# Hybrid encoder step: the recurrence chain of a mixing block placed one weight unit sooner, and the last two weight sums handed to the next block

## The chip, the cores and the metric

The kernel runs on one core of a Trainium2 chip. The metric is the device time of one execution in microseconds. Before the change three runs gave 2126.72 us at the median (2125.74 to 2132.39).

## The reference, cut to what matters

One layer of a streaming encoder works on 2048 prompt frames and 32 frames of a running stream, with a model width of 1024, all in float32. The mixing sub-layer projects the normalised input to q, k, v (sliding-window attention) and to u and a gate (the recurrent branch). The recurrent branch is:

```python
xc = conv_b + sum(conv_w[j] * upad[:, j:j + t] for j in range(CONV_WIDTH))
r = sigmoid(einsum('bthi,hij->bthj', xh, wa) + ba)      # xh: xc by heads of 64
i = sigmoid(einsum('bthi,hij->bthj', xh, wx) + bx)
log_a = -RG_C * r * softplus(-lam)
a = exp(log_a)
bt = sqrt(-expm1(2.0 * log_a)) * (i * xc)
h = scan(h_t = a_t * h_{t-1} + bt_t)
lru_out = gelu(gate) * h
h_out = x + concat([attn_out, lru_out]) @ w_out
y = h_out + square(relu(rmsnorm(h_out) @ w_up)) @ w_down
```

## The kernel before

The program has two stages. The mixing stage takes the tokens in five blocks: block 0 has 256 prompt tokens and the 32 of the running stream, blocks 1 to 4 have 448 each. Blocks 1 to 3 are the body of a hardware loop, so one code serves all three ("mid"); block 4 is "last". The second stage is the MLP; it needs sums and differences of quarters of w_up and w_down (a Strassen-like scheme), which GpSimd makes during the mixing stage and SyncE writes to `s_raw` in DRAM.

Every engine has one queue that it works through in the written order; semaphores are the only order between engines. In `mix_block` each engine runs over the weight units u = 0 to 13 of the input projection (0 to 3 give u, 4 to 7 the gate, 8 k, 9 v, 10 to 13 q). A float32 product is made of three products of a high and a low part. So for each unit ScalarE makes the high part of the weights two units ahead (`step1(u)` makes `w_hi` of unit u + 2 once the product of unit u is done, L974), VectorE takes the result out (`take_z`, L1401) and makes the low part `w_lo` of unit u + 2 (L1359), and TensorE makes unit u + 2 from both (L1843). Two banks of PSUM alternate, so unit u + 2 also needs that unit u has been taken out.

Into these units the recurrence is written by hand, at fixed values of u on each engine: convolution (DVE L1412, u = 0 to 3), the two gate matmuls (PE L1963, u = 2 to 5), the sigmoids (ACT L1097, u = 2 to 5), the exponentials (L1103, u = 6, 7), tanh (L1110, u = 7, 8), a Newton-like step (DVE L1540 to L1544, u = 7, 8), the square root (ACT L1117, u = 9), the drive (DVE L1549, u = 9, 10), the scan (L1564, u = 10, 11), the GeLU (ACT L1119, u = 10), the product with the gate (DVE L1570, u = 11, 12), the high part of the result (ACT L1139, u = 11, 12) and its low part (DVE L1581, behind u = 13). The chain goes by two halves h of the 512 channels. GpSimd has two products of it: ix by xc (L919), and ix by the drive (L924, `scan_in`), for which the scan waits.

After unit 13 come attention rounds and 16 output halves (`out_half`, two to a weight unit 14 to 21). In the second part of these the next block's input is transposed, its squares are made on ScalarE (L1004) and added up on GpSimd (L864, L868); TensorE sums them over the partitions (L1924, `sum_all1`) at the head of the next block, before its unit 0.

GpSimd makes a block's weight sums in half units v, each of four operations of 128x256 (L899, L901, L903, L905), at places named in `SUM_MADE`. The half units go through three buffers (`xrow` 0 and 1, `third`), v modulo 3; a load (`SUM_LOADS`) and a store (`SUM_STORES`) of a half unit are issued by SyncE at a step n = 2 to 22. At an even n (and at 21) SyncE first waits until `w_lo` has been made n times and then loads the next weights; the sums' loads and stores stand behind that. Block 0 makes 10 half units, a mid block 16, the last 6.

Of the kernel before, what the change touches and what calls it, by code (L numbers as in the profile page):

```python
# [24 lines left out]
F32 = mybir.dt.float32  # L25
# [46 lines left out]
SUM_STORES = {"first": {6: 0, 7: 1, 9: 2, 12: 3, 13: 4, 15: 5, 16: 6, 17: 7, 18: 8, 19: 9},  # L72
              "mid": {5: 0, 6: 1, 7: 2, 9: 3, 10: 4, 11: 5, 13: 6, 15: 7, 16: 8, 17: 9, 18: 10, 19: 11, 20: 12, 21: 13, 22: 14},
              "last": {9: 0, 11: 1, 12: 2, 15: 3, 16: 4, 18: 5}}
# [39 lines left out]
class Block1:  # L114
# [4 lines left out]
    def __init__(self, b, last=False):  # L119
        self.b, self.last = b, last  # L120
        self.first = isinstance(b, int) and b == 0
        self.kind = "first" if self.first else "last" if last else "mid"
        self.buffers = 2 if last else 3
# [18 lines left out]

    def sum_steps(self, j=None):

        first, mid = (range(2 * SUM_UNITS[k]) for k in ("first", "mid"))
        first, mid = (len([v for v in r if j in (None, v % 3)]) for r in (first, mid))
        return self.before(mid, first)
# [54 lines left out]
def build_program(nc, x_prompt, x_sample, cache_k, cache_v, state_conv, state_lru, norm_mix_g, w_in, attn_sinks,  # L202
# [4 lines left out]
    with ctx:  # L207
# [283 lines left out]
        def sum_buffer(blk, v):  # L491

            j = v % blk.buffers
            return xrow[:, j, :] if j < 2 else third[:, :]
# [49 lines left out]
        def _(sp):  # L544
# [60 lines left out]
            def load_sums(blk, v):  # L605

                half, b, (c, r) = v % 2, v % blk.buffers, blk.sum_unit(v // 2)
                for j, (mh, kh) in enumerate(QUARTERS):
                    dst = sum_quarter(blk, v, j)
                    if r < 2:  # L610
                        cols = bass.ds(4 * P * c + P * (2 * r + mh), P)
                        sp.dma_start(dst.rearrange("p (c n) -> p c n", c=2), wup_v[:, 4 * kh + 2 * half:4 * kh + 2 * half + 2, cols])\
                          .then_inc(sums_in[b], 16)
                    else:
                        rows, at = bass.ds(512 * c + 256 * half + P * kh, P), 512 * mh + 256 * (r % 2)
                        sp.dma_start(dst, w_down[0, rows, at:at + 256]).then_inc(sums_in[b], 16)

            def store_sums(blk, v):
                half, (c, r) = v % 2, blk.sum_unit(v // 2)
                rows = bass.ds(4 * P * c + P * (r + 4), P)  # L620
                sp.dma_start(s_raw[rows, :, 256 * half:256 * (half + 1)], sum_buffer(blk, v).rearrange("p (j n) -> p j n", j=4))\
                  .then_inc(sums_out[v % blk.buffers], 16)

            def move_sums(blk, n):
# [5 lines left out]
                if load is not None:  # L630
                    if load >= blk.buffers or not blk.first:
                        sp.wait_ge(sums_out[load % blk.buffers], 16 * blk.sum_steps(load % blk.buffers) + 16 * (load // blk.buffers))
                    load_sums(blk, load)
# [68 lines left out]
            def mix_block(blk):  # L702
# [36 lines left out]
                for half in range(2):  # L739
# [112 lines left out]
        def _(pool):  # L852
# [40 lines left out]
            def sum_step(blk, v):  # L893
# [3 lines left out]
                b, count = v % blk.buffers, v // blk.buffers + 1  # L897
# [14 lines left out]
            def mix_block(blk):  # L912
                n = blk.n
                if blk.last:
                    square_sums()
                make_sums(blk, "start")
# [15 lines left out]
                if blk.last:  # L932
                    return
# [32 lines left out]
        def _(act):  # L966
# [105 lines left out]
            def mix_block(blk):  # L1072
# [4 lines left out]
                for u in range(Z1):  # L1077
# [15 lines left out]
                    if 2 <= u < 6:  # L1093
                        j = u - 2
# [4 lines left out]
                    if u in (6, 7):  # L1099
                        act.wait_ge(sig_done, blk.before(8) + 4 * (u - 6) + 4)  # L1100
                        for j in (2 * (u - 6), 2 * (u - 6) + 1):
# [4 lines left out]
                    if u in (7, 8):  # L1106

                        act.wait_ge(act_chain, chain.base + chain.n)
                        for j in (2 * (u - 7), 2 * (u - 7) + 1):
                            nc.scalar.activation(tiles(rt, n)[:, j, :], tiles(rt, n)[:, j, :], ACT.Tanh,  # L1110
                                                 scale=decay[:, 1, j:j + 1]).then_inc(tanh_done, 1)
                    if u == 9:
                        if blk.last:
                            deviation2(0)
                        for h in range(2):
                            act.wait_ge(newton, blk.before(2) + h + 1)
                            nc.scalar.activation(pair(rt, n, h), pair(rt, n, h), ACT.Sqrt, scale=4.0).then_inc(sqrt_done, 1)  # L1117
                    if u == 10:
# [17 lines left out]
                    if u in (11, 12):  # L1136
                        h = u - 11
# [213 lines left out]
        def _(dve):  # L1351
# [161 lines left out]
            def mix_block(blk):  # L1513
# [5 lines left out]
                for u in range(Z1):  # L1519
# [15 lines left out]
                    if u in (7, 8):  # L1535
                        h = u - 7
# [8 lines left out]
                    if u in (9, 10):  # L1545
                        h = u - 9
# [7 lines left out]
                    if u in (10, 11):  # L1554
                        h = u - 10
# [11 lines left out]
                    if u in (11, 12):  # L1567
                        h = u - 11
# [10 lines left out]
                for h in range(2):  # L1579
                    dve.wait_ge(lru_hi, blk.before(2) + h + 1)  # L1580
                    nc.vector.tensor_tensor(mix_lo[:, 4 + 2 * h:6 + 2 * h, 0:n], tiles(rt, n)[:, 2 * h:2 * h + 2, :],  # L1581
                                            mix_hi.bitcast(F32)[:, 4 + 2 * h:6 + 2 * h, 0:n], ALU.subtract).then_inc(lru_lo, 1)
# [254 lines left out]
        def _(pe):  # L1837
# [88 lines left out]
            def mix_block(blk):  # L1926
# [5 lines left out]
                for u in range(Z1):  # L1932
# [20 lines left out]
                    if 2 <= u < 6:  # L1953
                        j = u - 2
# [209 lines left out]
```

## Time and profile before

| | us |
|---|---|
| median of three runs | 2126.72 |
| profiled execution, its own time | 2129.67 |
| its span | 2127.9 |
| mixing stage, block 0 | 0 to about 149 |
| block 1 | about 149 to 293 |
| block 2 | about 293 to 446 |
| block 3 | about 446 to 596 |
| block 4 | about 596 to 765 |
| MLP stage | about 765 to the end |
| TensorE busy over the span | 1981.0 (93%) |
| VectorE busy | 1527.5 (72%) |
| ScalarE busy | 1011.6 (48%) |
| GpSimd busy | 438.9 (21%) |

A row of a timeline has the start, the duration, the engine, the line, the operation, its output and inputs, and in brackets the idle time of the engine before it with what ended that. L12 is line 12 of the kernel before. PE is TensorE, DVE VectorE, ACT ScalarE, POOL GpSimd, SPq the queue of SyncE.

### The profile page before, as it was taken

The page shows a single profiled execution, that of the slowest core. Times are in us where ns is not written, and L with a number is a line of the kernel's source. Part 1 is how long each engine was busy: PE and PEld are TensorE (multiplying, and loading weights), DVE is VectorE, ACT ScalarE, POOL GpSimd, SP SyncE. Part 2 cuts the span into 40 slices and gives each one's busy share as a digit, 9 for nine tenths or more (in the row PEclk, how much of TensorE's full clock was granted, in tenths as well). Part 3 has the DMA queues.
Part 4 walks back from the last instruction along what each step waited for, and adds up shares of the span by engine and source line. Part 5 has one row for each costly group of instructions (what it writes and reads, how often), then busy time and mean ns, then how long its engine had stood idle before and what let it go on. Part 6 is the DMA issues. An engine that isn't in the chain of part 4 may idle for free.

```text
span 2127.9 us, 34242 instructions
## 1 busy us (share of the span) xinstructions
PE 1981.0 (93%) x11669; PEld 1876.5 (88%) x11669; DVE 1527.5 (72%) x2183; ACT 1011.6 (48%) x1967; POOL 438.9 (21%) x405
## 2 busy tenths in 40 slices
PE   6789889889988889999999989999999989999997
PEld 6778778678777679999999889999999889999997
DVE  7757866777688788878887866666766856666666
ACT  5555545554644455554555544443334523333333
POOL 3536655566568100100000011000000000000000
PEclk9989999999999899999999999999999999999999
DMA  6756677676665589988999988768878767777774
GB/s 179 225 173 217 177 232 220 182 222 216 197 214 176 144 300 304 319 294 282 348 341 291 304 263 244 237 206 255 271 232 270 238 212 217 216 216 217 217 217 128
DMA packets 396816, 500.91 MB, mean 235 GB/s; under 512 B 27776, under 2 KB 301728, under 8 KB 396672
## 3 DMA queue, kind: packets, MB, share of 16 engines
q1 hardware_dynamic: 394784, 493.38, 74.9%
q0 software_dynamic: 1888, 5.67, 0.8%
q8 instruction: 83, 1.36, 0.3%
q14 instruction: 61, 0.50, 0.1%
HBM read 375.36 MB, written 123.68 MB: 235 GB/s over the span
## 4 chain that ended last, share of the span: by engine, by line
PE 67%; DVE 11%; issue 8%; POOL 7%; DMA 3%; ACT 3%; SPq 1%; POOLq 0%; DVEq 0%; ACTq 0%
PE results L2059 19%; PE tail L2059 14%; PE scores_a L2059 14%; PE results L1843 10%; PE aux L2059 8%; DVE w_lo L1359 2%; PE aux L1963 1%; POOL prob L930 1%; DVE hn_lo L1500 1%; DMA out<-yout 1%; POOL xrow L899 1%; DMA s_scratch<-w_hi 1%; POOL xrow L903 1%; POOL xrow L901 1%; POOL third L901 1%
## 5 line engine op out<-in xcount | busy, mean ns | idle before, releaser
L1038 ACT ACTIVATE w_hi<-w_raw 128x512 fp32r<-128x512 f32 (+1 forms) x360 | 240.8, 690 | 379.8 <-PE results L2059 165.3
L1510 DVE TENSOR_TENSOR w_lo<-w_raw,w_hi 128x512 fp32r<-128x512 f32 (+1 forms) x360 | 275.5, 779 | 49.0 <-ACT w_hi L1038 48.6
L1843 PE MATMUL results<-xg_hi,w_hi 128*128 128x448 f32 (+1 forms) x560 | 215.7, 385 | 27.1 <-DVE w_lo L1359 20.9
L1843 PE MATMUL results<-xg_lo,w_hi 128*128 128x448 f32 (+1 forms) x560 | 203.0, 363 | 0.0
L1843 PE MATMUL results<-xg_hi,w_lo 128*128 128x448 f32 (+1 forms) x560 | 202.7, 362 | 0.0
L2059 PE MATMUL results<-hn_hi,w_hi 128*128 128x348 f32 x576 | 187.4, 325 | 10.9 <-DVE x L1756 5.0
L974 ACT ACTIVATE w_hi<-raw 128x1024 fp32r<-128x1024 f32 x110 | 116.4, 1058 | 162.6 <-PE results L1843 158.9
L1359 DVE TENSOR_TENSOR w_lo<-raw,w_hi 128x1024 fp32r<-128x1024 f32 x110 | 155.3, 1412 | 49.4 <-ACT w_hi L974 49.3
L2059 PE MATMUL results<-hn_hi,w_lo 128*128 128x348 f32 x576 | 185.8, 323 | 0.0
L2059 PE MATMUL results<-hn_lo,w_hi 128*128 128x348 f32 x576 | 185.6, 322 | 0.0
L2059 PE MATMUL scores_a<-hn_hi,w_hi 128*128 128x348 f32 x480 | 156.1, 325 | 2.2 <-DVE x L1756 1.8
L2059 PE MATMUL scores_a<-hn_hi,w_lo 128*128 128x348 f32 x480 | 155.1, 323 | 0.0
L2059 PE MATMUL scores_a<-hn_lo,w_hi 128*128 128x348 f32 x480 | 154.7, 322 | 0.0
L1843 PEld LDWEIGHTS results<-xg_hi,w_hi 128*128 128x128 f32 x560 | 110.1, 197 | 44.3 <-issue 23.0
L950 POOL DMA_DIRECT2D out<-yout x12 | 6.4, 541 | 652.6 <-DVE yout L1676 652.6
L1723 DVE TENSOR_TENSOR hcur<-tail,hcur 128x696 f32<-128x696 f32 x96 | 84.7, 882 | 70.8 <-PE tail L2059 70.7
L2059 PE MATMUL aux<-hid_hi,w_hi 128*128 128x348 f32 x384 | 124.9, 325 | 11.0 <-DVE hid_lo L1691 7.1
L1843 PE MATMUL results<-mix_hi,w_hi 128*128 128x448 f32 (+1 forms) x320 | 123.2, 385 | 11.3 <-DVE hacc L1454 7.8
L2059 PE MATMUL results<-hid_hi,w_hi 128*128 128x348 f32 x384 | 124.9, 325 | 7.3 <-issue 5.5
L2059 PE MATMUL tail<-hid_hi,w_hi 128*128 128x348 f32 x384 | 123.4, 321 | 2.1 <-DVE hcur L1723 2.1
L2059 PE MATMUL results<-hid_lo,w_hi 128*128 128x348 f32 x384 | 124.5, 324 | 0.0
L2059 PE MATMUL results<-hid_hi,w_lo 128*128 128x348 f32 x384 | 124.0, 323 | 0.0
(274 smaller groups left out, 5669.3 us busy)
## 6 DMA issues: line engine op xcount, KB each, us to landing
w_lo<-s_scratch SPq DMA_DIRECT2D x128, 512.0 KB, 4.4
w_hi<-s_scratch SPq DMA_DIRECT2D x256, 256.0 KB, 3.6
w_raw<-in_w_up SPq DMA_DIRECT2D x144, 256.0 KB, 4.5
w_raw<-in_w_down SPq DMA_DIRECT2D x144, 256.0 KB, 4.4
raw<-in_w_in SPq DMA_DIRECT2D x70, 512.0 KB, 5.1
w_raw<-s_raw SPq DMA_DIRECT2D x64, 512.0 KB, 5.5
s_scratch<-w_lo SPq DMA_DIRECT2D x64, 512.0 KB, 5.9
s_scratch<-w_hi SPq DMA_DIRECT2D x128, 256.0 KB, 6.1
```

Of the source, the lines that this page charges most:

```text
L899: nc.gpsimd.tensor_tensor(s1, s3, s1, ALU.add).then_inc(sums_done, 1)
L901: nc.gpsimd.tensor_tensor(s3, s2, s3, ALU.subtract).then_inc(sums_done, 1)
L903: nc.gpsimd.tensor_tensor(s2, s1, s2, ALU.subtract).then_inc(sums_done, 1)
L930: nc.gpsimd.tensor_tensor(prob[m, r % 2, :, :nk], prob[m, r % 2, :, :nk], share, ALU.mult).then_inc(probs_done, 1)
L974: nc.scalar.activation(like_unit1(w_hi[n % 2], n % U1), raw_unit1(n % U1), ACT.Copy).then_inc(w_hi_done, 1)
L1038: nc.scalar.activation(ring(w2_hi, u, ks[0], len(ks)), raw_slots(u, ks[0], len(ks)), ACT.Copy)\
L1359: nc.vector.tensor_tensor(like_unit1(w_lo[n % 2], m), raw_unit1(m), like_unit1(w_hi[n % 2].bitcast(F32), m), ALU.subtract).then_inc(w_lo_d ...
L1500: nc.vector.tensor_tensor(hn_lo[:, k, :, :], hn_source(k), hn_hi.bitcast(F32)[:, k, :, :], ALU.subtract)\
L1510: nc.vector.tensor_tensor(w2_lo[u.s][:, PHYS[ks[0]]:PHYS[ks[0]] + len(ks), :], raw_slots(u, ks[0], len(ks)), ring(w2_hi.bitcast(F32), u, k ...
L1723: nc.vector.tensor_tensor(x, bank2(u, k), x, ALU.add).then_inc(acc_done, 1)
L1843: last = nc.tensor.matmul(out, wt, x(kx), start=(start and i == 0 and part == 0), stop=(stop and i == len(ks) - 1 and part == 2))
L2059: last = nc.tensor.matmul(out, w, x, start=start and part == 0, stop=stop and part == 2, skip_group_check=True)
```

## The change

On ScalarE, VectorE and TensorE every step of the recurrence from the gate matmuls on stands one unit earlier. The low part of the recurrent result moves from behind unit 13 into units 12 and 13. The last two half units of blocks 0 to 3 (called -2 and -1 there) are made by GpSimd at the begin of the next block, ahead of its half units 0 and 1, in place of rounds 1 and 2 (block 0) or between the additions of squares (mid blocks). Buffers, loads and stores are renumbered for that; in a mid block half unit 1 is loaded at n = 4 (3 before), 2 at 5 (4 before), 15 at 20 and 14 at 22; in block 0 half unit 8 is loaded at n = 18, ahead of the next block's input.

```diff
-SUM_LOADS = {"first": {2: 0, 3: 1, 5: 2, 8: 3, 9: 4, 11: 5, 13: 6, 15: 7, 16: 8, 17: 9},
-             "mid": {2: 0, 3: 1, 4: 2, 6: 3, 7: 4, 8: 5, 10: 6, 11: 7, 12: 8, 14: 9, 16: 10, 17: 11, 18: 12, 19: 13, 20: 14, 21: 15},
+SUM_LOADS = {"first": {2: 0, 3: 1, 5: 2, 8: 3, 9: 4, 11: 5, 14: 6, 16: 7, 18: 8, 20: 9},
+             "mid": {2: 0, 4: 1, 5: 2, 6: 3, 7: 4, 8: 5, 10: 6, 11: 7, 12: 8, 14: 9, 16: 10, 17: 11, 18: 12, 19: 13, 20: 15, 22: 14},
              "last": {6: 0, 7: 1, 10: 2, 12: 3, 13: 4, 16: 5}}
...
-SUM_MADE = {"first": {"start": (0, 1), "ix0": (2,), "ix1": (3, 4), "scan": (5, 6), 0: (7,), 1: (8,), 2: (9,)},
-            "mid": {"start": (0, 1, 2), "ix0": (3, 4), "ix1": (5, 6), "scan": (7, 8), 0: (9,), 2: (10,), 3: (11,), 5: (12,), 6: (13,),
-                    "squares2": (14,), "squares5": (15,)},
-            "last": {"ix0": (0,), "ix1": (1, 2), "scan": (3, 4), 2: (5,)}}
+SUM_MADE = {"first": {"start": (0, 1), "ix0": (2,), "ix1": (3, 4), "scan": (5, 6), 1: (7,)},
+            "mid": {"start": (-2, -1, 0, 1), "ix0": (2, 3, 4), "ix1": (5, 6), "scan": (7, 8), 0: (9,), 2: (10,), 3: (11,),
+                    5: (12,), 6: (13,)},
+            "last": {"start": (-2, -1), "ix0": (0,), "ix1": (1, 2), "scan": (3, 4), 2: (5,)}}
...
+    def buffer(self, v):
+        if self.last:
+            return v % 2
+        return v - 14 if v >= 14 else (v + (1 if self.first else 2)) % 3
...
@@ SyncE, after the first half of the output's store
-                    if blk.kind == "mid" and half == 0:
-                        sp.wait_ge(sums_done, 4 * blk.sum_steps() + 64)
-                        store_sums(blk, 15)
@@ GpSimd
+                make_sums(blk, "start")
                 if blk.last:
                     square_sums()
-                make_sums(blk, "start")
...
-                for c in range(1, KT):
-                    add_square(blk.next(), c)
-                    make_sums(blk, f"squares{c}")
+                if not blk.last:
+                    sum_squares(blk.next())
@@ ScalarE (each body as before, with the unit's number one lower)
-                    if 2 <= u < 6:        # sigmoids
+                    if 1 <= u < 5:
-                    if u in (6, 7):       # exponentials
+                    if u in (5, 6):
-                    if u in (7, 8):       # tanh
+                    if u in (6, 7):
+                    if u == 8:            # square roots, then in u == 9 the GeLU
...
-                    if u in (11, 12):     # high part of the result
+                    if u in (10, 11):
@@ VectorE
-                    if u in (7, 8):       # Newton step
+                    if u in (6, 7):
-                    if u in (9, 10):      # drive
+                    if u in (8, 9):
-                    if u in (10, 11):     # scan
+                    if u in (9, 10):
-                    if u in (11, 12):     # product with the gate
+                    if u in (10, 11):
...
-                for h in range(2):
-                    dve.wait_ge(lru_hi, blk.before(2) + h + 1)
-                    nc.vector.tensor_tensor(mix_lo[:, 4 + 2 * h:6 + 2 * h, 0:n], tiles(rt, n)[:, 2 * h:2 * h + 2, :],
+                    if u in (12, 13):
+                        h = u - 12
+                        dve.wait_ge(lru_hi, blk.before(2) + h + 1)
+                        nc.vector.tensor_tensor(mix_lo[:, 4 + 2 * h:6 + 2 * h, 0:n], tiles(rt, n)[:, 2 * h:2 * h + 2, :],
@@ TensorE
-                    if 2 <= u < 6:        # gate matmuls, wait for the convolution
-                        j = u - 2
+                    if 1 <= u < 5:
+                        j = u - 1
                         pe.wait_ge(conv_done, blk.before(4) + j + 1)
```

## Rows read from the trace of the kernel before

**Rows 1.** TensorE's costliest groups to 765 us: busy, mean ns | idle before, releasers.
```profile
L1843 PE MATMUL results<-xg_hi,w_hi 128*128 128x448 f32 (+1 forms) x560 | 215.7, 385 | 27.1 <-DVE w_lo L1359 20.9 <-DVE xg_lo L1369 6.2
...
L1872 PE MATMUL scores_a<-kT,qT 64*128 64x128 f32 (+2 forms) x152 | 15.9, 320 | 14.9 <-DVE qT L1401 14.9
...
L1924 PE MATMUL aux<-sumsq,ones 128*128 128x448 f32 (+1 forms) x10 | 7.2, 818 | 17.2 <-POOL sumsq L868 17.2
```

**Rows 2.** Timeline of TensorE at the heads of blocks 2, 3 and 4.
```profile
298.93 1.86 PE L1924 MATMUL aux<-sumsq,ones 128*128 128x448 f32 x2 [5.74 <-POOL sumsq L868]
...
452.03 1.86 PE L1924 MATMUL aux<-sumsq,ones 128*128 128x448 f32 x2 [5.75 <-POOL sumsq L868]
...
602.10 1.86 PE L1924 MATMUL aux<-sumsq,ones 128*128 128x448 f32 x2 [5.75 <-POOL sumsq L868]
```

**Rows 3.** Timeline of GpSimd at the end of block 2.
```profile
441.15 3.63 POOL L868 TENSOR_TENSOR sumsq<-sumsq,sq 128x448 f32<-128x448 f32 x3
444.73 0.76 POOL L899 TENSOR_TENSOR xrow<-xrow 128x256 f32<-128x256 f32 x1
...
449.00 2.97 POOL L868 TENSOR_TENSOR sumsq<-sumsq,sq 128x448 f32<-128x448 f32 x2
```

**Rows 4.** Chain that ended last: start, duration; block 0's last output halves, a gate pair, unit 6.
```profile
144.38 4.95 PE results L1843 x24
...
177.84 1.50 PE aux L1963 x4
...
185.79 19.84 PE results L1843 x96
...
338.39 9.92 PE results L1843 x48
...
489.66 9.73 PE results L1843 x48
...
640.32 9.92 PE results L1843 x48
```

**Rows 5.** Stretch behind block 3's head: busy by engine (count), PEclk the granted clock.
```profile
452.00:455.00 3.00, 2.97 (x6) 2.04 (x7) 3.00 (x6) 0.63 (x1) 0.00 (x0) 0.50 0.63 225
```

**Rows 6.** Timeline of VectorE at the heads of blocks 1, 2 and 3.
```profile
158.14 2.12 DVE L1412 SCALAR_TENSOR_TENSOR xc<-uT,vec,xc 128x448 f32<-128x448 f32 x3
...
310.00 3.32 DVE L1412 SCALAR_TENSOR_TENSOR xc<-uT,vec,xc 128x448 f32<-128x448 f32 x3
...
447.31 3.67 DVE L1369 SCALAR_TENSOR_TENSOR xg_lo<-xT,vec,xg_hi 128x448 fp32r<-128x448 f32 x3
...
453.10 1.87 DVE L1369 SCALAR_TENSOR_TENSOR xg_lo<-xT,vec,xg_hi 128x448 fp32r<-128x448 f32 x3
```

**Rows 7.** Timeline of VectorE in block 2, units 7 and 10.
```profile
349.43 1.63 DVE L1359 TENSOR_TENSOR w_lo<-raw,w_hi 128x1024 fp32r<-128x1024 f32 x1 [0.47 <-ACT w_hi L974]
...
370.01 4.38 DVE L1564 TENSOR_TENSOR_SCAN xc<-av,carry,ix 128x448 f32<-128x448 f32 x2
```

**Rows 8.** Timeline of GpSimd in block 2, half unit 6 and the product for the scan.
```profile
360.09 0.74 POOL L899 TENSOR_TENSOR xrow<-xrow 128x256 f32<-128x256 f32 x1 [10.11 <-DMA xrow<-in_w_up]
...
365.09 2.13 POOL L924 TENSOR_TENSOR ix<-ix,rt 128x896 f32<-128x896 f32 x1
```

**Rows 9.** Timeline of TensorE in block 2: the first output half.
```profile
387.34 0.74 PE L1843 MATMUL results<-mix_hi,w_hi 128*128 128x448 f32 x1 [0.17 <-DVE mix_lo L1581]
```

**Rows 10.** Timeline of block 0: VectorE's first convolution; TensorE's unit 2.
```profile
31.63 3.95 DVE L1412 SCALAR_TENSOR_TENSOR xc<-uT,vec,xc 128x256 f32<-128x256 f32 x6
...
31.81 0.57 PE L1843 MATMUL results<-xg_hi,w_hi 128*128 128x288 f32 x1 [2.80 <-DVE w_lo L1359]
```

**Rows 11.** Timeline of block 0's end: one half unit's load; TensorE's first transposes.
```profile
95.50 2.57 SPq L612 DMA_DIRECT2D third<-in_w_up  x4
...
122.35 0.99 PE L1859 MATMUL aux<-ident,xc 112*128 112x112 f32 x8 [1.53 <-DMA xc<-in_x_prompt]
```

**Rows 12.** Timeline of GpSimd in block 4, half unit 2.
```profile
663.75 0.74 POOL L899 TENSOR_TENSOR xrow<-xrow 128x256 f32<-128x256 f32 x1 [0.87 <-DMA xrow<-in_w_down]
```

More of the change, by code:

```diff
@@ L122, in __init__ @@
         self.kind = "first" if self.first else "last" if last else "mid"
-        self.buffers = 2 if last else 3
         self.n = FIRST + SAMPLE if self.first else B1
@@ L141, in before, with steps_before @@
         return (each if in_first is None else in_first) + (self.b - 1) * each
+    def buffer(self, v):
+        if self.last:
+            return v % 2
+        return v - 14 if v >= 14 else (v + (1 if self.first else 2)) % 3
+    def steps_before(self, v):
+        return len([w for w in range(v) if self.buffer(w) == self.buffer(v)]) if v >= 0 else -1
     def sum_steps(self, j=None):
-        first, mid = (range(2 * SUM_UNITS[k]) for k in ("first", "mid"))
-        first, mid = (len([v for v in r if j in (None, v % 3)]) for r in (first, mid))
+        first, mid = (Block1(0), Block1(1))
+        first, mid = (len([v for v in range(2 * SUM_UNITS[blk.kind]) if j in (None, blk.buffer(v))]) for blk in (first, mid))
         return self.before(mid, first)
@@ L605, in load_sums @@
             def load_sums(blk, v):
-                half, b, (c, r) = v % 2, v % blk.buffers, blk.sum_unit(v // 2)
+                half, b, (c, r) = v % 2, blk.buffer(v), blk.sum_unit(v // 2)
                 for j, (mh, kh) in enumerate(QUARTERS):
@@ L630, in move_sums @@
                 if load is not None:
-                    if load >= blk.buffers or not blk.first:
-                        sp.wait_ge(sums_out[load % blk.buffers], 16 * blk.sum_steps(load % blk.buffers) + 16 * (load // blk.buffers))
+                    b, used = blk.buffer(load), blk.steps_before(load)
+                    if used or not blk.first:
+                        sp.wait_ge(sums_out[b], 16 * blk.sum_steps(b) + 16 * used)
                     load_sums(blk, load)
@@ L1098, in mix_block @@
                                                  bias=vec[:, at + j:at + j + 1]).then_inc(sig_done, 1)
-                    if u in (6, 7):
-                        act.wait_ge(sig_done, blk.before(8) + 4 * (u - 6) + 4)
-                        for j in (2 * (u - 6), 2 * (u - 6) + 1):
+                    if u in (5, 6):
+                        act.wait_ge(sig_done, blk.before(8) + 4 * (u - 5) + 4)
+                        for j in (2 * (u - 5), 2 * (u - 5) + 1):
                             nc.scalar.activation(tiles(av, n)[:, j, :], tiles(rt, n)[:, j, :], ACT.Exp,
@@ L1105, in mix_block @@
                             chain.n += 1
-                    if u in (7, 8):
+                    if u in (6, 7):
                         act.wait_ge(act_chain, chain.base + chain.n)
-                        for j in (2 * (u - 7), 2 * (u - 7) + 1):
+                        for j in (2 * (u - 6), 2 * (u - 6) + 1):
                             nc.scalar.activation(tiles(rt, n)[:, j, :], tiles(rt, n)[:, j, :], ACT.Tanh,
                                                  scale=decay[:, 1, j:j + 1]).then_inc(tanh_done, 1)
+                    if u == 8:
+                        for h in range(2):
+                            act.wait_ge(newton, blk.before(2) + h + 1)
+                            nc.scalar.activation(pair(rt, n, h), pair(rt, n, h), ACT.Sqrt, scale=4.0).then_inc(sqrt_done, 1)
                     if u == 9:
@@ L1578, in mix_block @@
                             nc.vector.tensor_copy(state[:, 24:28], carry[:, :]).then_inc(state_set, 1)
[L1579 to L1582 removed]
+                    if u in (12, 13):
+                        h = u - 12
+                        dve.wait_ge(lru_hi, blk.before(2) + h + 1)
+                        nc.vector.tensor_tensor(mix_lo[:, 4 + 2 * h:6 + 2 * h, 0:n], tiles(rt, n)[:, 2 * h:2 * h + 2, :],
+                                                mix_hi.bitcast(F32)[:, 4 + 2 * h:6 + 2 * h, 0:n], ALU.subtract).then_inc(lru_lo, 1)
                 bound(blk, 0)
```

29 lines of the change are left out of this document (12 added, 17 removed).

## The prediction

> **What bounds the kernel now.** I read the page's slices of the span first: TensorE is busy nearly throughout the MLP stage, and its gaps lie in the first 765 us, the mixing stage, the only one that the change touches. The groups of instructions for that stretch then say what TensorE waits for there [rows 1]: 20.9 us for weight low parts, 14.9 for q, both made by VectorE, and 17.2 for the sum of squares made by GpSimd. The timeline puts these 17.2 at three heads, 5.74, 5.75 and 5.75 us before blocks 2, 3 and 4 [rows 2]. On GpSimd's own timeline the additions of squares are cut in two by half units of weight sums [rows 3]: the second one runs from 444.73 to 449.00, 4.27 us, and the next additions start only behind it. The idle time costs more than itself: in the stretch behind it TensorE was granted 0.50, its lower level of 1.2 GHz [rows 5].
>
> I measure each head from the end of the last output half to the start of unit 6. With the starts and idle times [rows 2] and the starts of unit 6 [rows 4] that is 338.39 - 293.19 = 45.2, 489.66 - 446.28 = 43.4 and 640.32 - 596.35 = 44.0. Block 1, whose squares have no half units between them, takes 185.79 - 149.33 = 36.5 (149.33 is 144.38 + 4.95).
>
> **Part A, the half units leave the squares (heads of blocks 2, 3, 4).** Two half units, about 8.5 us, go from between the additions. The seven additions are then some 1.2 us each (3.63 for three [rows 3]) and end before the last output half does, so the whole 5.75 goes. What is late next is VectorE: the last weight low part, three low parts of x, the reciprocal, unit 0 taken out, and the first convolution. In block 1, where VectorE had GpSimd out of its way, the first convolution ended at 160.26 (158.14 + 2.12 [rows 6]), 10.9 behind the last output half. Now the two moved half units lie just there. Three low parts of x took 3.67 beside GpSimd and 1.87 alone; a convolution took 3.32 and 2.12 [rows 6]. So I add 1.8 and 1.2: the first convolution ends 13.9 after the last output half. The gate matmuls, one unit sooner, now wait for just that convolution behind unit 1. From there four gate pairs (1.50) and four units (19.84 for four [rows 4]) make 25.8, and unit 6 starts at 39.7. The gains are 5.5, 3.7 and 4.3, together 13.5. The stall before the gates, some 3 us, can lower the clock; at the lower level a stretch of 3 us does half its work [rows 5], so it costs between 0 and 1.5 each; I take 1.0. Part A: 10.5 us gained. Bounds: 22.5 if VectorE is not slowed at all (unit 6 at 36.7), 9.0 with the clock at its worst.
>
> On this slowing the Trainium skill (SBUF — State Buffer, Who interferes with whom) goes further than the row: a VectorE instruction with two SBUF inputs and a GpSimd instruction that reads SBUF shut each other out for a whole instruction. By that a low part of x (0.62 alone in the row) could wait out a whole GpSimd operation (0.76 [rows 3]) and take about 1.4 instead of the 1.22 that the row shows; each head would be some 0.4 later, and the sum 1.6 worse over four heads.
>
> **Part B, the head of block 1.** It had no half units between its squares and nothing to win. The two of block 0 now run beside its low parts: 1.8 more. Half unit 0 comes later, so the convolution itself keeps its 2.12. Unit 6 starts at 10.9 + 1.8 + 25.8 = 38.5 instead of 36.5: 2.0 lost. Bounds: 0.2 (no slowing) and 3.2 (the convolution slowed too).
>
> **Part C, block 0.** Its first convolution ends at 31.63 + 3.95 = 35.58, while unit 2 already started at 31.81 [rows 10]. Now the gates stand between unit 1 and unit 2 and wait for that convolution; with a gate pair of about 1 us (1.50 by 288 to 448 columns) unit 2 starts at 36.6, 4.8 later. The pair that stood behind unit 2 comes back: 3.8 lost. With 1.0 for the order of the chain (part D) I take 4.8; bounds 1.0, if the later stalls on VectorE swallow the delay, and 6. At this block's end the load of half unit 8, 2.57 us of issue, now stands on SyncE's queue ahead of the next block's input, where only a store stood; TensorE already waited 1.53 for that input [rows 11], so nothing covers it: 2.0 lost, bounds 0 and 2.57.
>
> **Part D, the chain one unit sooner (blocks 1 to 3).** The Newton step starts about a unit (19.84 / 4 = 5.0) sooner on VectorE, into time in which it waits for TensorE. But the scan needs GpSimd's product, and that stands behind half unit 6. Its load is issued behind `w_lo` of unit 9, which ended at 351.06 [rows 7]; GpSimd got it at 360.09 after waiting 10.11, worked 5.0, and the product ran to 367.22 [rows 8]: 16.2 behind `w_lo`. The scan started at 370.01, 19.0 behind it [rows 7]. GpSimd's other two half units move into its idle head of the block, but this load keeps its place. So the scan comes only 2.8 sooner, less about 0.8 because `w_lo` of unit 9 now stands behind the first Newton step: 2.0. On VectorE the scan is written one unit earlier, so one more take-out and one more `w_lo` (1.63 [rows 7]), together about 2.2, come behind it, and `w_hi` of unit 13, which used to be free, now waits on ScalarE behind the high part of the result: about 1.4 more. The first output half was 17.3 behind the scan (387.34 [rows 9] less 370.01) and is now 20.9 behind it: 1.6 later against TensorE's units. TensorE's waits move ahead of units 12 and 13, and the one at the output halves shrinks; I give 0.6 back. 1.0 lost in each of three blocks: 3.0. Bounds for one block: 2.0 gained, if the product is ready when the drive is, and 3.0 lost.
>
> **Part E, block 4.** The same, with half unit 2, whose load GpSimd also waits for, at 663.75 [rows 12], and with the reciprocals for the MLP's input now ahead of the low parts of the result. I take 3.0 lost of the 4.3 won at its head; bounds 0 and 4.3. The MLP stage is only shifted.
>
> **Sum.** 10.5 - 2.0 - 4.8 - 2.0 - 3.0 - 3.0 = -4.3: 4.3 us slower. The profiled execution took 2129.67 (span 2127.9 and 1.8 around it), so 2134.0 for its like; the median of the runs is 2.95 lower, so 2131.0 against 2126.72.
>
> **The rivals.**
> *Faster.* GpSimd's half units do not hinder VectorE at the heads: the first convolution ends at 10.9, part A is 22.5 and part B 0.2. All else the same, the sum is 22.5 - 0.2 - 12.8 = 9.5 gained: 2117. For it speaks that half unit -2 may be loaded so late that the low parts are done; against it the doubling [rows 6]. It decides from the point where the first convolution ends within 11 us of the last output half.
> *Slower.* The gates of units 2, 3 and 4 wait too. A convolution must end within a unit and a gate pair (6.5 us) of the previous unit's end; a take-out, a `w_lo` and a slowed convolution need about that much. At 0.8 us for each of three gate pairs in four blocks it costs 9.6 more: 2140.6. For it speaks the 3.32 [rows 6], against it that GpSimd often waits for loads in these units.
> *The wait at the heads stays.* The change does not do what it says if the squares themselves, which ScalarE makes between weight parts, are as late as the half units made them; then part A is 0 and the time 2126.7 + 14.8 = 2141.5. Against it: ScalarE's later squares wait for additions.
>
> **How the numbers follow.** Forecast 0.52, faster 0.22, slower 0.18, heads unchanged 0.08. The forecast's own range is 2125 to 2137. A measurement of this kernel tells a change from none at about 0.3%, 6.4 us. The forecast gives 0.03 to faster, 0.33 to no change and 0.16 to slower; the faster rival 0.15 and 0.07; the two slower ones 0.21 to slower and 0.05 to no change. That makes 0.18, 0.45 and 0.37. The range reaches to the rivals' own times, 2117 to 2142, which leaves about a tenth on either side.
>
> **What would show it.** Right: the heads of blocks 2 to 4 without a wait for GpSimd, and a new wait of the gate matmuls L1963 for the convolution at every block's unit 1; the product L924 still behind a half unit that waited for its load, with VectorE idle before the scan; TensorE waiting before units 12 and 13; in block 0 unit 2 near 36.6 and a longer wait for the next input. Wrong: heads near 36.5 in blocks 2 to 4, no idle time on VectorE before the scan, or the first output half more than 2 us nearer to unit 6 than its 48.9 in block 2.

## The result, and the profile after

| | before | after |
|---|---|---|
| median of six runs | 2129.20 | 2139.23 |
| lowest to highest | 2125.74 to 2132.39 | 2135.59 to 2144.19 |
| profiled execution (span) | 2129.67 (2127.9) | 2144.19 (2142.3) |
| end of the last output half in the mixing stage | 759.60 | 768.30 |

The change makes the kernel slower: the ratio of after to before is 1.0045, 95% interval 1.0029 to 1.006, so about 10 us, where 4.3 us slower was forecast (2131.0 in 2117 to 2142). The measured 2139.2 lies in that range but beyond the forecast's own 2125 to 2137.

The profiled execution of after is the longest of its six. 8.7 of its 14.5 us lie in the mixing stage; the other 5.8 lie behind it, in code that the change does not touch. From the last output half to the end of the span before took 1368.3, after 1374.0, and the ten kernels below, with the same code there, 1367.4 to 1372.2. So I read the mixing stage alone for the mechanism, and medians for the time.

TensorE's costliest groups of after to 765 us (as [rows 1]):

```profile
L1848 PE MATMUL results<-xg_hi,w_hi 128*128 128x448 f32 (+1 forms) x560 | 219.7, 392 | 41.3 <-DVE w_lo L1363 32.6 <-DVE xg_lo L1373 8.4
...
L1968 PE MATMUL aux<-xc,gate_w 128*128 128x448 f32 (+1 forms) x80 | 35.9, 576 | 21.8 <-DVE xc L1416 15.6 <-issue 6.1
...
L1877 PE MATMUL scores_a<-kT,qT 64*128 64x128 f32 (+2 forms) x152 | 15.0, 305 | 4.4 <-DVE qT L1405 4.2
...
L1929 PE MATMUL aux<-sumsq,ones 128*128 128x448 f32 (+1 forms) x10 | 4.8, 567 | 0.0
```

The wait for the squares is gone (17.2 to 0.0) and that for q fell (14.9 to 4.4). In their place stand 21.8 before the gate matmuls (1.5 before the change) and 32.6 instead of 20.9 for weight low parts: 27.7 us of waits went and 32.0 came, so the next question is where each lies. TensorE at the heads, as [rows 2], and the gate matmuls that now wait there:

```profile
163.57 1.77 PE L1968 MATMUL aux<-xc,gate_w 128*128 128x448 f32 x4 [1.47 <-DVE xc L1416]
...
183.70 1.77 PE L1968 MATMUL aux<-xc,gate_w 128*128 128x448 f32 x4 [0.78 <-DVE xc L1416]
...
301.23 0.91 PE L1929 MATMUL aux<-sumsq,ones 128*128 128x448 f32 x2
314.78 1.77 PE L1968 MATMUL aux<-xc,gate_w 128*128 128x448 f32 x4 [1.73 <-DVE xc L1416]
335.03 1.77 PE L1968 MATMUL aux<-xc,gate_w 128*128 128x448 f32 x4 [0.72 <-DVE xc L1416]
...
465.88 2.58 PE L1968 MATMUL aux<-xc,gate_w 128*128 128x448 f32 x4 [1.87 <-DVE xc L1416]
...
618.35 3.35 PE L1968 MATMUL aux<-xc,gate_w 128*128 128x448 f32 x4 [4.28 <-DVE xc L1416]
635.99 2.04 PE L1968 MATMUL aux<-xc,gate_w 128*128 128x448 f32 x4 [2.08 <-DVE xc L1416]
```

The middle of block 2, GpSimd, VectorE and TensorE in turn (as [rows 7 to 9]):

```profile
364.77 0.90 POOL L906 TENSOR_TENSOR third<-third 128x256 f32<-128x256 f32 x1 [7.19 <-DMA third<-in_w_up]
...
369.06 4.17 POOL L931 TENSOR_TENSOR ix<-ix,rt 128x896 f32<-128x896 f32 x2
```

```profile
371.29 4.36 DVE L1568 TENSOR_TENSOR_SCAN xc<-av,carry,ix 128x448 f32<-128x448 f32 x2 [3.60 <-POOL ix L931]
```

```profile
378.18 0.74 PE L1848 MATMUL results<-xg_hi,w_hi 128*128 128x448 f32 x1 [5.76 <-DVE w_lo L1363]
385.86 0.47 PE L1848 MATMUL results<-xg_hi,w_hi 128*128 128x448 f32 x1 [1.05 <-DVE w_lo L1363]
392.37 0.47 PE L1848 MATMUL results<-mix_hi,w_hi 128*128 128x448 f32 x1
```

The product L931 stands behind a half unit that waited 7.19 for its load; VectorE stood idle 3.60 before the scan; TensorE waits before units 12 and 13.

Each block cut at the same points in both traces: the previous output's end, the start of unit 6 (taken, as in [rows 4], where the matmul ahead of it ends), the start of the first output half, and the output's end. Gains are positive:

| us | head, before | after | gain | unit 6 to first output half, before | after | gain | output halves' gain | whole block's gain |
|---|---|---|---|---|---|---|---|---|
| block 1 | 36.5 | 40.2 | -3.7 | 48.8 | 52.3 | -3.6 | -0.1 | -7.4 |
| block 2 | 45.2 | 40.3 | +4.9 | 49.0 | 50.7 | -1.8 | -1.2 | +1.9 |
| block 3 | 43.4 | 40.9 | +2.4 | 48.4 | 50.6 | -2.2 | -0.1 | +0.1 |
| block 4 | 44.0 | 48.1 | -4.1 | 55.9 | 53.7 | +2.2 | -0.7 | -2.5 |

With block 0 (end at 149.33 before, 150.15 after: -0.8) that is the 8.7 of the trace.

### The profile page after: what moved, and what is told of

It reads as the page before. It is cut to its first block, busy times and chain, and to the rows that moved or that the text cites. A ratio compares the mean times of both kernels' runs of the same rounds, so it can differ in the third digit from the quotient of the medians.

```text
span 2142.3 us, 34272 instructions
## 1 busy us (share of the span) xinstructions
PE 1987.5 (93%) x11669; PEld 1876.5 (88%) x11669; DVE 1529.3 (71%) x2183; ACT 1012.6 (47%) x1967; POOL 443.4 (21%) x405
## 3 DMA queue, kind: packets, MB, share of 16 engines
q8 instruction: 83, 1.36, 0.3%
## 4 chain that ended last, share of the span: by engine, by line
PE 59%; issue 13%; POOL 12%; DVE 8%; DMA 4%; ACT 2%; SPq 1%; POOLq 0%; DVEq 0%; ACTq 0%
PE results L2064 19%; PE tail L2064 14%; PE scores_a L2064 14%; PE aux L2064 8%; PE results L1848 3%; POOL xrow L906 2%; POOL xrow L908 2%; POOL xrow L910 2%; DMA out<-hid_y 1%; POOL prob L937 1%; DVE hn_lo L1504 1%; DMA s_scratch<-w_hi 1%; POOL xrow L912 1%; DVE w_lo L1363 1%; POOL sumsq L875 1%
## 5 line engine op out<-in xcount | busy, mean ns | idle before, releaser
L1848 PE MATMUL results<-xg_hi,w_hi 128*128 128x448 f32 (+1 forms) x560 | 219.7, 392 | 41.3 <-DVE w_lo L1363 32.6
L1363 DVE TENSOR_TENSOR w_lo<-raw,w_hi 128x1024 fp32r<-128x1024 f32 x110 | 150.0, 1364 | 44.4 <-ACT w_hi L978 44.4
L1848 PE MATMUL results<-mix_hi,w_hi 128*128 128x448 f32 (+1 forms) x320 | 120.7, 377 | 12.2 <-DVE hacc L1458 11.5
L2064 PE MATMUL aux<-hid_lo,w_hi 128*128 128x348 f32 x384 | 124.3, 324 | 0.0
L2064 PE MATMUL aux<-hid_hi,w_lo 128*128 128x348 f32 x384 | 124.3, 324 | 0.0
```

The source lines that it names most:

```text
L1363: nc.vector.tensor_tensor(like_unit1(w_lo[n % 2], m), raw_unit1(m), like_unit1(w_hi[n % 2].bitcast(F32), m), ALU.subtract).then_inc(w_lo_d ...
L1848: last = nc.tensor.matmul(out, wt, x(kx), start=(start and i == 0 and part == 0), stop=(stop and i == len(ks) - 1 and part == 2))
L2064: last = nc.tensor.matmul(out, w, x, start=start and part == 0, stop=stop and part == 2, skip_group_check=True)
```

## The experiments

Each time is a median of 5 to 12 runs beside the kernel before on the same chip, where that gave 2128.3 to 2131.2; the ratio is to that kernel (1.0045 for the change). The last column and all rows are from one execution of each kernel.

| kernel | median | ratio, 95% interval | last output half ends |
|---|---|---|---|
| sums part alone | 2114.51 | 0.9921 (0.9898 to 0.9945) | 746.5 |
| chain part alone | 2146.70 | 1.0077 (1.0055 to 1.0098) | 777.1 |
| product ahead of half units | 2125.98 | 0.9986 (0.9972 to 0.9999) | 756.8 |
| gates behind units 2 to 5 | 2121.02 | 0.9961 (0.9948 to 0.9974) | 746.8 |
| both mends | 2113.29 | 0.9916 (0.9897 to 0.9935) | 740.7 |
| small half units at the heads | 2125.83 | 0.9977 (0.9962 to 0.9992) | 757.2 |
| small squares in block 4 | 2135.13 | 1.0020 (1.0005 to 1.0034) | 762.9 |
| sums alone, last product ahead | 2110.66 | 0.9903 (0.9884 to 0.9921) | 745.6 |
| change, late reciprocals | 2142.31 | 1.0055 (1.0037 to 1.0074) | 770.6 |
| sums alone, both | 2112.94 | 0.9920 (0.9900 to 0.9939) | 742.0 |

**The two halves of the change, alone.** The first kernel has the change's SUM tables, buffers, loads and GpSimd order with the chain of before; the second has the chain's hunks with the sums of before.

```diff
@@ sums part alone, against the change: the whole chain as before, of which
-                    if 1 <= u < 5:
-                        j = u - 1
+                    if 2 <= u < 6:
+                        j = u - 2
...
@@ chain part alone, against the change: the tables and GpSimd's order as before, of which
-                if not blk.last:
-                    sum_squares(blk.next())
+                for c in range(1, KT):
+                    add_square(blk.next(), c)
+                    make_sums(blk, f"squares{c}")
```

> The weight sums moved as in the change, the recurrence chain where it was before. Theory (the sums part is what wins, at the heads of blocks 2 to 4; the chain part is what loses): TensorE's wait for GpSimd's squares at these heads (5.75 us each) is gone and no gate matmul waits for a convolution, since the gates stand behind unit 2; unit 6 starts about 38 us after the last output half in blocks 2 to 4 instead of 45, 43 and 44, the middle of each block as before; 18 gained, less 2 for low parts slowed in block 1 and 2 in block 0: about 2115 against 2129. Rival (the half units beside VectorE at the heads cost as much as the wait they replace): heads at 41 to 43, time within 5 us of 2129.

> The recurrence chain one unit sooner as in the change, the weight sums where they were before. Theory (the chain part loses on its own): the 5.75 us waits at the heads stay; the gate matmuls wait behind unit 1 for the convolution (some 3 us more in block 0, about 1 us in the others); the scan waits for GpSimd's product, which stands behind half unit 6 and its load, so TensorE waits about 5 us before unit 12 instead of 3 and the first output half comes 2 to 3 us later in blocks 1 to 3: 2129 plus 10 to 14, about 2141. Rival (a sooner chain wins and the half units at the heads take it back): 2129 or less.

Both theories held: 2114.5 for the 2115 expected, and 17 us lost by the chain part, somewhat more than the 10 to 14 expected. Sums alone, block 2's head: no wait for squares, and a first convolution as slow as in the change that no gate waits for, because the gates stand a unit later. VectorE, then TensorE:

```profile
304.57 2.84 DVE L1416 SCALAR_TENSOR_TENSOR xc<-uT,vec,xc 128x448 f32<-128x448 f32 x3
```

```profile
294.15 0.91 PE L1928 MATMUL aux<-sumsq,ones 128*128 128x448 f32 x2
310.40 1.67 PE L1967 MATMUL aux<-xc,gate_w 128*128 128x448 f32 x4
```

The last gate pair ended 36.8 to 37.5 us after the last output half in all of blocks 1 to 4. In the chain part alone, block 2, TensorE, VectorE, TensorE:

```profile
307.93 1.86 PE L1925 MATMUL aux<-sumsq,ones 128*128 128x448 f32 x2 [5.73 <-POOL sumsq L868]
320.70 1.77 PE L1964 MATMUL aux<-xc,gate_w 128*128 128x448 f32 x4 [0.47 <-DVE xc L1412]
```

```profile
376.69 4.36 DVE L1564 TENSOR_TENSOR_SCAN xc<-av,carry,ix 128x448 f32<-128x448 f32 x2 [4.41 <-POOL ix L924]
```

```profile
383.59 0.74 PE L1844 MATMUL results<-xg_hi,w_hi 128*128 128x448 f32 x1 [5.94 <-DVE w_lo L1359]
```

The parts do not add. By ratio, each known to about 0.2%, they make -0.79% and +0.77%, and together +0.45% where their sum is nothing. The gate wait of 0.47 here is 1.73 in the change: half units -2 and -1 now lie ahead of a convolution that the chain part has made urgent.

**The wait before unit 12.**

```diff
-SUM_MADE = {"first": {"start": (0, 1), "ix0": (2,), "ix1": (3, 4), "scan": (5, 6), 1: (7,)},
-            "mid": {"start": (-2, -1, 0, 1), "ix0": (2, 3, 4), "ix1": (5, 6), "scan": (7, 8), 0: (9,), 2: (10,), 3: (11,),
+SUM_MADE = {"first": {"start": (0, 1), "ix0": (2,), "scan": (3, 4, 5, 6), 1: (7,)},
+            "mid": {"start": (-2, -1, 0, 1), "ix0": (2, 3, 4), "ix1": (5,), "scan": (6, 7, 8), 0: (9,), 2: (10,), 3: (11,),
                     5: (12,), 6: (13,)},
-            "last": {"start": (-2, -1), "ix0": (0,), "ix1": (1, 2), "scan": (3, 4), 2: (5,)}}
+            "last": {"start": (-2, -1), "ix0": (0,), "ix1": (1,), "scan": (2, 3, 4), 2: (5,)}}
```

> The changed kernel with the half units that stand on GpSimd's queue ahead of the scan's product put behind it: half unit 6 in blocks 1 to 3, half unit 2 in block 4, half units 3 and 4 in block 0. Theory (the scan waits for the product only because the product is queued behind a half unit whose load is late): VectorE's idle time before the scan (3.6 to 5.2 us in blocks 1 to 3) goes to under 1, TensorE's wait before unit 12 falls from 5.5 to 6.4 us to about 2, and the time falls by about 3 us a block, 12 in all: 2127 against 2139. Rival (the order on VectorE and ScalarE, a low part behind the scan and a high part behind the result, sets the end anyway): the wait before unit 12 moves to units 12 and 13 or the output halves, time within 3 us of 2139.

13 us came back by the medians, 12 were expected. Block 2, GpSimd, VectorE, TensorE:

```profile
359.36 2.50 POOL L931 TENSOR_TENSOR ix<-ix,rt 128x896 f32<-128x896 f32 x1 [5.85 <-DVE rt L1553]
```

```profile
364.64 4.38 DVE L1568 TENSOR_TENSOR_SCAN xc<-av,carry,ix 128x448 f32<-128x448 f32 x2
```

```profile
371.56 0.46 PE L1848 MATMUL results<-xg_hi,w_hi 128*128 128x448 f32 x1 [2.36 <-DVE w_lo L1363]
379.25 0.47 PE L1848 MATMUL results<-xg_hi,w_hi 128*128 128x448 f32 x1 [2.58 <-DVE w_lo L1363]
```

GpSimd now waits for VectorE's drive, not the reverse, and the scan starts without idle time. Part of the wait before unit 12 turned into one before unit 13 (1.05 to 2.58), the rival's point. The theory's 3 us a block do not all arrive, though. Between unit 6 and the first output half blocks 1 to 3 gained 3.6, 1.5 and 1.9, but their output halves took 2.0, 0.2 and 1.8 longer (the granted clock there was 1.00 in blocks 1 and 3 of the change and is 0.97 here). Of the 11.5 us by which the mixing stage is shorter in the trace, 5.7 lie in block 4's head, whose code this edit leaves alone. So the wait's cause is shown, and its price is not.

**The gates.** The gate matmuls and sigmoids go back; nothing else does.

```diff
@@ ScalarE and TensorE, on the changed kernel
-                    if 1 <= u < 5:
-                        j = u - 1
+                    if 2 <= u < 6:
+                        j = u - 2
```

> The changed kernel with the gate matmuls and their sigmoids back behind units 2 to 5, the rest of the chain (exponentials, Newton steps, scan, output) still one unit sooner. Theory (the gates behind unit 1 wait for a convolution that VectorE has just begun, and that is lost outright): no gate matmul waits for a convolution any more; 3 us back in block 0, 2 to 2.5 each in blocks 1 to 3, up to 6 in block 4, since the exponentials start behind the last sigmoid at about the same time: 12 gained, 2127 against 2139. Rival (TensorE would wait for VectorE a little later anyway, at the low weight parts): the waits turn up before units 9 to 12 and the time stays within 4 us of 2139.

18 us, more than the 12 expected: no gate matmul waits for a convolution in any block (TensorE's only gate waits are 1.77 in block 0, for ScalarE), and the last gate pair stands 36.9 to 37.5 behind the last output half in blocks 1 to 4, as with the sums alone. In block 2, where the change waited 1.73:

```profile
309.12 1.67 PE L1968 MATMUL aux<-xc,gate_w 128*128 128x448 f32 x4
```

**Both mends.** The two diffs above together.

> The changed kernel with both mends: the gate matmuls and sigmoids back behind units 2 to 5, and the half units that stood ahead of the scan's product put behind it. Theory (the two losses lie in different places and add up): the gate mend gave 18 and the product mend 13, so 2139 - 31 = 2108, below the 2114.5 of the sums part alone, and the sooner chain would then be worth 6. Rival (with the product in time the middle of a block is set by VectorE's own order, the low parts of units 12 and 13 behind the scans, however soon the chain begins): from the last gate matmul to the first output half takes 48 to 50 us as in the kernel with the sums part alone (48.4), and the time is 2113 to 2117.

Here my theory fell and the rival held: 2113.3, no better than the sums alone. Block 2's scan starts 27.2 us behind the last gate pair (328.02), 4 us sooner than with the sums alone (362.26 - 331.15 = 31.1). The first output half is then 21.6 behind the scan, against 17.3:

```profile
355.17 4.38 DVE L1568 TENSOR_TENSOR_SCAN xc<-av,carry,ix 128x448 f32<-128x448 f32 x2
```

```profile
362.08 0.46 PE L1848 MATMUL results<-xg_hi,w_hi 128*128 128x448 f32 x1 [2.48 <-DVE w_lo L1363]
369.76 0.47 PE L1848 MATMUL results<-xg_hi,w_hi 128*128 128x448 f32 x1 [1.00 <-DVE w_lo L1363]
376.79 0.47 PE L1848 MATMUL results<-mix_hi,w_hi 128*128 128x448 f32 x1
```

What the chain wins ahead of the scan it gives back behind it, so the sooner chain is worth nothing that these runs can tell. That the extra low parts and take-outs on VectorE are the whole of it was not tried by moving them.

**What slows the convolutions.** Two kernels leave work out: GpSimd's additions of half units -2 and -1 in blocks 1 to 4, and its squares for the MLP's first input in block 4, all but the first, are cut to 8 columns.

```diff
-                s1, s2, s3, s4 = (sum_quarter(blk, v, j) for j in range(4))
+                s1, s2, s3, s4 = (sum_quarter(blk, v, j)[:, 0:8] if v < 0 else sum_quarter(blk, v, j) for j in range(4))
```

```diff
-                        nc.gpsimd.tensor_tensor(sq_tile(), x, x, ALU.mult).then_inc(hq_sq, 1)
+                        nc.gpsimd.tensor_tensor(sq_tile()[:, 0:8], x[:, 0:8], x[:, 0:8], ALU.mult).then_inc(hq_sq, 1)
...
-                        nc.gpsimd.tensor_tensor(sums_flat(), sums_flat(), sq_tile(), ALU.add).then_inc(hq_sum, 1)
+                        nc.gpsimd.tensor_tensor(sums_flat()[:, 0:8], sums_flat()[:, 0:8], sq_tile()[:, 0:8], ALU.add).then_inc(hq_sum, 1)
```

> The changed kernel; GpSimd's four additions of each of the two moved half units (those at the beginning of blocks 1 to 4) work on 8 of 256 columns, so their sums are left out; loads, stores and semaphores stay. Theory (these half units lie beside VectorE's low parts and slow them): three low parts of x fall from 3.31 us to below 2, the first convolution ends about 11.5 us after the last output half instead of 13.3, the gate matmuls' wait at unit 1 (1.5 to 1.9 in blocks 1 to 3) goes, and 1.5 to 2 us a head, some 6 to 7 in all, come back: about 2133 against 2139. Rival (VectorE's order alone makes the convolution late): the first convolution stays at 13 and the time within 3 us of 2139.

> The changed kernel; in block 4 GpSimd's products and additions for the squares of the MLP's first input work on 8 columns behind the first one, so that sum is left out. Theory (block 4's head is late because these operations with two inputs lie beside the convolutions that the gate matmuls now wait for): convolutions there take 2.1 to 3.3 us instead of 5.4, the two waits of 4.28 and 2.08 us fall to about 1.5 together, and unit 6 of block 4 starts some 40.5 us after the last output half instead of 48.2; 5 to 7 us gained, about 2133. Rival (the convolutions are late for VectorE's own order or for the reciprocal): the waits stay within 1 us of what they were, time about 2139.

Block 2's head on VectorE in the changed kernel, then with small half units, VectorE and TensorE:

```profile
303.85 3.31 DVE L1373 SCALAR_TENSOR_TENSOR xg_lo<-xT,vec,xg_hi 128x448 fp32r<-128x448 f32 x3
...
311.83 2.83 DVE L1416 SCALAR_TENSOR_TENSOR xc<-uT,vec,xc 128x448 f32<-128x448 f32 x3
```

```profile
306.35 1.87 DVE L1373 SCALAR_TENSOR_TENSOR xg_lo<-xT,vec,xg_hi 128x448 fp32r<-128x448 f32 x3
...
312.89 2.12 DVE L1416 SCALAR_TENSOR_TENSOR xc<-uT,vec,xc 128x448 f32<-128x448 f32 x3
```

```profile
315.14 1.77 PE L1968 MATMUL aux<-xc,gate_w 128*128 128x448 f32 x4 [0.58 <-DVE xc L1416]
```

Low parts and convolution run at their undisturbed times, and the first gates start 11.06 us behind the last output half in blocks 1 to 3 instead of 13.3 to 13.4. The time fell by 13, twice the expectation: the last gate pair comes 1.9, 2.0 and 2.9 sooner in blocks 1 to 3 and 8.1 in block 4. Of these 8.1 up to 5.7 need not be the edit's: with the product ahead the last gate pair of block 4 came 5.7 sooner too, and there that head's code is unchanged.

Block 4, VectorE, in the changed kernel and with small squares:

```profile
612.85 5.44 DVE L1416 SCALAR_TENSOR_TENSOR xc<-uT,vec,xc 128x448 f32<-128x448 f32 x3
...
630.46 5.48 DVE L1416 SCALAR_TENSOR_TENSOR xc<-uT,vec,xc 128x448 f32<-128x448 f32 x3
```

```profile
615.10 3.09 DVE L1416 SCALAR_TENSOR_TENSOR xc<-uT,vec,xc 128x448 f32<-128x448 f32 x3
...
628.86 2.12 DVE L1416 SCALAR_TENSOR_TENSOR xc<-uT,vec,xc 128x448 f32<-128x448 f32 x3
```

The two gate waits (4.28 and 2.08) became one of 1.92, which stands beside the first square, left whole, and the last gate pair ends 36.1 behind the last output half instead of 43.2. The median gained 4 rather than these 7. The 4.28 is one execution's: with the same code at that head, the kernel with the product ahead had three waits of 1.91, 1.44 and 1.36, the one with late reciprocals two of 2.89 and 2.60.

**Block 4's end.**

```diff
-                    if blk.last and u >= 12:
-                        inverse(0, u - 12)
...
+                    if blk.last and r in (1, 2):
+                        inverse(0, r - 1)
```

The last line of the table as in "the wait before unit 12" goes onto the sums part alone in the first of three kernels, this diff onto the change in the second, and both onto the sums part alone in the third.

> The sums part alone (the kernel of 2114.5 us), with half unit 2 of block 4 put behind the scan's product, where VectorE waited 2.10 us for the product. Theory (that wait is on the path): TensorE's wait of 4.35 us before unit 12 of block 4 falls to about 2.3; 2 us gained, 2112.5. Rival (VectorE's reciprocals for the MLP's input, which stand ahead of the low parts of the result in this block, set the end): the 2 us turn up as a longer wait at q or the output halves, no change in time.

> The changed kernel with the two reciprocals for the MLP's first input (2.3 us each, on VectorE in block 4, ahead of the low parts of the result) put behind rounds 1 and 2 of the attention. Theory (they stand between the recurrence's result and the low parts that the first output half of block 4 waits for, and VectorE is what that stretch waits for): from the last gate matmul to the first output half of block 4 takes about 55 us instead of 58.6, TensorE's wait of 3.13 us for q goes, and 3 to 4 us are gained, 2136. Rival (they fill time in which VectorE waits for ScalarE's high parts, and come back as a wait in the attention rounds): time within 1.5 us of 2139.

> The sums part alone, with half unit 2 of block 4 behind the scan's product and the two reciprocals behind rounds 1 and 2 of the attention. With half unit 2 moved alone 2.9 us of wait before unit 12 went and 2.1 came back as a longer wait for q (6.05 us), behind the first reciprocal. Theory (the reciprocals kept that gain from showing): the wait for q falls below 4 us, the first output half of block 4 comes about 53 us after the last gate matmul instead of 57.2, and the time is 2107 against 2111. Rival (the attention rounds are VectorE's too, and the 4.6 us of reciprocals only move there): 2110 to 2112.

None of the three theories is shown by time: the first expected 2112.5 and the time was 2110.7, but that cannot be told from 2114.5. With half unit 2 behind the product, TensorE's wait (it stands before unit 13 there, not 12) fell from 4.35 to 1.45 and that for q rose from 3.98 to 6.05. With the reciprocals moved too, the first output half came 51.1 behind the last gate pair instead of 57.2, but from there to the end of the output took 68.1 instead of 62.7: TensorE waited 0.81 and 2.34 more for shares of attention, whose steps on VectorE now stood behind a reciprocal of 2.32 each. On the changed kernel late reciprocals gained nothing either. The four kernels between 2110.7 and 2114.5 cannot be told apart; at the median all beat both kernels by 14 us or more. The smallest edit among them is the sums part alone.

## Why the prediction was right, and where its sizes were not

**Part A, right in mechanism, too large: 10.5 forecast, 3.3 measured** (+4.9, +2.4, -4.1). The squares' wait went, the half units moved beside VectorE, and the first convolution ended 13.2 to 13.3 us behind the last output half in blocks 2 and 3 against the 13.9 forecast. The step that failed is "From there four gate pairs (1.50) and four units ... make 25.8". It took 27.0 and 27.7 there, because a later gate pair waited too (0.72 in block 2) and the matmuls behind the first ran slow (2.58 for a pair in block 3, where the granted clock of 466 to 469 us was 0.62). In block 4 it was much worse: GpSimd's squares for the MLP lie beside the convolutions there in both kernels, and I left them out, having read that head as one like the others. Small squares show it. How much is that execution's own stays open: with the product ahead the same head took 42.4 instead of 48.1.

**Part B, 2.0 lost forecast, 3.7 measured.** The convolution ended 13.3 behind against 12.7, and a second gate pair waited 0.78.

**Part C, 6.8 lost forecast, 0.8 measured.** The gates at unit 1 did hold TensorE (6.13 us, where it was idle 2.80 before), unit 2 did start late (37.65 against the forecast 36.6), and the first output half came 6.4 later (97.83 against 91.42):

```profile
36.00 1.30 PE L1968 MATMUL aux<-xc,gate_w 128*128 128x288 f32 x2 [6.13 <-issue]
...
37.65 0.85 PE L1848 MATMUL results<-xg_hi,w_hi 128*128 128x288 f32 x1
```

The part that failed is what lies behind it, which the forecast took as unchanged: from the first output half to the block's end 57.9 us became 52.3. TensorE's wait of 4.37 for one share became two of 2.03 and 1.45, and its matmuls ran faster: busy 46.3 us before and 41.0 after, granted clock 0.78 from 108 to 126 us before, 1.00 from 113 to 128 us after. That half units 8 and 9 no longer stand on GpSimd ahead of these shares does not explain it: the sums part alone has that too, and there a share is waited for 5.04 and the stretch takes 56.9 (58.3 and 54.0 in the two kernels built on it, with the same code in block 0). Three kernels with the change's own code in block 0, those with small half units, small squares and late reciprocals, took 54.1 to 54.4, so some 2 of the 5.6 are one execution's. The chain part alone waits 5.75 and takes 57.5; its first output half comes 6.9 later and block 0 ends at 155.82, 6.5 later, against the 4.8 forecast without the load. No run separates the clock from the waits, and the cause stays open. The 2.0 for the load ahead of the next input was too much: that wait was 2.06 against 1.53, and 1.10 with the sums alone, 1.80 with the chain alone, which keeps the old load order.

**Part D, right in mechanism, too small: 3.0 lost forecast, 9.0 measured** (middles and output halves of blocks 1 to 3). In block 2 the steps came out nearly to the figure: the scan 2.0 sooner against unit 6 (29.6 against 31.6, forecast 2.0) and the first output half 21.1 behind it (forecast 20.9). The 0.6 "given back" did not come. In block 1 the scan was no sooner (31.2 against 31.3), with 5.23 of idle time before it. One loss was not foreseen: the last two output halves wait 1.79 for VectorE's take-out in each of these blocks, where they waited 0.56; the sums part alone has it too.

**Part E, 3.0 lost forecast, 1.6 gained measured.** The wait for the load of half unit 2 was there (2.77 idle before the scan), but TensorE's waits for q and for the first output half, 4.87 and 2.23 before, were 3.13 and none, and moving the reciprocals away gained no time.

**The rivals.** The faster one is out: with the half units made small the low parts take 1.87 and the convolution 2.12, so they do hinder VectorE. The slower one, with 2140.6 the nearest in time, is true in part: later gate pairs waited in four of five blocks, but one pair each, 3.6 in blocks 1 to 4 together instead of 9.6. The heads did not stay as they were.

So the sign and the places were right. That the total was nearer than its terms is luck: against the forecast A came out 7.2 worse, B 1.7 worse, D 6.0 worse, C 6.0 better and E 4.6 better, 4.4 worse in all, so the loss is twice the forecast in the trace and 10.0 against 4.3 by the medians. By the 0.3% from which the prediction tells a change this is slower, to which it gave 0.37, less than the 0.45 for no change. What the forecast lacked was the split. It booked the gate wait into part A, and there it hid that one half of the change was worth 15 us and the other cost 17.

## What to carry to other kernels

When a change has two parts, price each alone, with the other as it was: here a gain of 15 and a loss of 17 stood in one sum, and the better kernel was half of the change. Before moving work forward, look at what it waits for and what its result waits behind: here a step one unit earlier found its inputs just begun, and with that mended the time saved ahead of the scan was lost behind it. Before a background job is moved next to a short operation, ask whether anything waits for that operation; the same slow convolution cost nothing a unit later.

## What the runs showed of the hardware

VectorE and GpSimd operations that both take two inputs from SBUF stretch each other operation by operation. A convolution of three operations took 2.12 alone, 2.83 beside half units and 5.48 beside squares of 696 columns, 1.83 an operation; three low parts took 1.87 and 3.31. VectorE's reciprocal at the head of block 2, which has one input, kept its 2.94 beside a GpSimd addition of 0.74 (2.95 and 0.72 to 0.74 where neither met the other). The Trainium skill (SBUF — State Buffer, Who interferes with whom) calls the port pair that the two share an exclusive lock. The rows agree that each holds the other up, but for less than a whole operation. If a low part waited out a whole GpSimd operation it would take about 1.4, as the prediction worked out; it took 1.10 here, nearer to the 1.22 of [rows 6]. For the convolution beside squares it would be 2.1 to 2.4, an estimate from 0.71 alone and GpSimd's 1.35 and 1.67 where VectorE left it nearly undisturbed; it took 1.83.

How many of the three operations meet GpSimd decides. In block 4 of the change GpSimd began its squares 0.27 us ahead of the convolution (612.58 and 612.85), all three operations were stretched, and the convolution took 5.44. With late reciprocals it began 0.18 behind, the first operation was through in 0.68, and the convolution took 4.05; with the product ahead it began 0.82 behind, two were through, and it took 3.08. GpSimd began when a load from `h_scratch` had landed. So the length of an execution moves by microseconds with the arrival of one load.
